# Hybrid decoder layer, router and end of the program: contiguous token gather, filler products in TensorE's waits, last expert group reordered, norm folded into a Tanh scale

## Time and profile before

| what | value |
|---|---|
| device time, median of 3 | 743.82 us (743.32 to 745.43) |
| time of the profiled execution | 743.77 us |
| span of its trace | 741.9 us |
| PE busy | 657.4 us (89%) |
| DVE busy / ACT busy | 232.0 / 137.1 us |
| router logits of q = 1 ready | 449.6 us |
| first gate and up product starts / ends | 467.5 / 474.6 us |
| last gate and up product starts / last down product starts / ends | 669.9 / 688.5 / 692.2 us |
| gate product of the last stage | 704.8 to 732.5 us |

### The profile page before, as it was taken

One profiled execution on the slowest core, in us unless ns is written; L12 is line 12 of the kernel. 1 busy time (PEld: TensorE's weight loads), 2 busy tenths in 40 slices (PEclk: granted clock), 3 DMA queues, 4 the chain that ended last, 5 costly groups with the idle time before them and its releaser, 6 DMA issues.

```text
span 741.9 us, 8295 instructions
## 1 busy us (share of the span) xinstructions
PE 657.4 (89%) x3495; PEld 456.3 (62%) x3495; DVE 232.0 (31%) x510; ACT 137.1 (18%) x336; POOL 13.1 (2%) x18
## 2 busy tenths in 40 slices
PE   3999999999999999999999986978868769878894
PEld 2588878855878888888888445625425344352342
DVE  2006345444567634454211134202102101011323
ACT  3014122222231141212000020111010010110304
POOL 1000000000111101000000000000000000000000
PEclk9999999999999999999999995989989998998998
DMA  8963373242433056063198873399999999999101
GB/s 257 338 166 110 114 263 143 92 158 94 106 114 114 1 116 226 0 227 114 26 345 311 344 267 153 137 423 423 421 418 424 420 421 421 420 422 404 61 0 57
DMA packets 63038, 168.22 MB, mean 227 GB/s; under 512 B 22334, under 2 KB 27928, under 8 KB 50584
## 3 DMA queue, kind: packets, MB, share of 16 engines
q1 hardware_dynamic: 63000, 167.68, 60.3%
HBM read 166.62 MB, written 1.05 MB: 226 GB/s over the span
## 4 chain that ended last, share of the span: by engine, by line
PE 70%; DMA 19%; SPq 5%; DVE 3%; ACT 2%; issue 1%; DVEq 0%; ACTq 0%
PE ps L585 68%; DMA s_wslot<-w_exp_up 12%; DMA s_work<-w_exp_up 3%; DMA s_segments<-w_exp_up 2%; SPq L469 2%; DMA s_cst<-cst 1%; PE ps L659 1%; SPq L521 1%; SPq L522 1%; ACT s_xn L1139 1%; SPq L480 0%; SPq L496 0%; ACT L1143 0%; ACT s_work L1181 0%; DVE s_x L1868 0%
## 5 line engine op out<-in xcount | busy, mean ns | idle before, releaser
L585 PE MATMUL ps<-s_hT,s_wslot 128*128 128x256 f32 (+1 forms) x976 | 211.6, 384 | 4.0 <-DMA s_wslot<-w_in 3.4
L585 PEld LDWEIGHTS ps<-s_hT,s_wslot 128*128 128x128 f32 (+1 forms) x976 | 178.8, 188 | 30.3 <-DMA s_wslot<-w_in 3.7
L585 PE MATMUL ps<-s_work 128*32 128x512 f32 (+9 forms) x288 | 79.7, 460 | 7.5 <-DMA s_wslot<-w_exp_up 5.0
L585 PE MATMUL ps<-s_wslot,s_work 128*32 128x512 f32 (+1 forms) x368 | 69.2, 618 | 14.7 <-DMA s_wslot<-w_exp_up 6.6
L585 PE MATMUL ps<-s_wslot,s_hT 128*128 128x512 f32 (+1 forms) x224 | 68.0, 460 | 0.1
L585 PEld LDWEIGHTS ps<-s_work,s_xn 128*128 128x128 f32 x256 | 61.9, 334 | 4.1 <-issue 2.3
L585 PE MATMUL ps<-s_work,s_xn 128*128 128x128 f32 x256 | 61.6, 401 | 1.0 <-DVE s_work L1848 1.0
L585 PE MATMUL ps<-s_segments,s_work 128*32 128x512 f32 (+2 forms) x144 | 55.7, 536 | 6.8 <-DMA s_wslot<-w_exp_up 6.8
L585 PEld LDWEIGHTS ps<-s_wslot,s_hT 128*128 128x128 f32 x224 | 35.3, 192 | 29.3 <-issue 28.8
L585 PEld LDWEIGHTS ps<-s_wslot,s_work 128*32 128x32 f32 x368 | 19.5, 119 | 38.7 <-issue 37.5
L585 PE MATMUL ps<-s_yT_a,s_work 128*128 128x512 f32 x64 | 31.5, 617 | 10.4 <-DVE s_x L1868 9.2
(11 more groups left out here) (299 smaller groups left out, 678.6 us busy)
## 6 DMA issues: line engine op xcount, KB each, us to landing
s_wslot<-w_in SPq DMA_DIRECT2D x12, 2048.0 KB, 8.3
s_wslot<-w_exp_gate SPq DMA_DIRECT2D x19, 1024.0 KB, 12.6
s_wslot<-w_exp_up SPq DMA_DIRECT2D x19, 1024.0 KB, 14.6
s_wslot<-w_exp_down SPq DMA_DIRECT2D x19, 1024.0 KB, 11.8
s_work<-w_exp_gate SPq DMA_DIRECT2D x7, 1024.0 KB, 13.1
s_work<-w_exp_up SPq DMA_DIRECT2D x7, 1024.0 KB, 14.4
s_work<-w_exp_down SPq DMA_DIRECT2D x7, 1024.0 KB, 11.9
s_segments<-w_exp_gate SPq DMA_DIRECT2D x6, 1024.0 KB, 12.2
```

The source lines that it names most:

```text
L585: return pe.matmul(out, lhsT, rhs, start=start, stop=stop, skip_group_check=True)
```

```diff
...
+        PLE_TILES = [(0, 0, 0, 512, 2), (0, 1, 0, 512, 3), (1, 0, 0, 512, 0), (1, 1, 0, 256, 1), (1, 1, 256, 256, 6)]
...
-            for q in range(QT):
-                sp.wait_ge(out_done, q + 1)
-                sp.dma_start(out_dram[:, q, :], xnv[:, q, :]).then_inc(o_dma, 16)
-            sp.wait_ge(o_dma, 32)
+            for k, (q, d0, d1) in enumerate(((0, 0, D), (1, 0, 512), (1, 512, D))):
+                sp.wait_ge(out_done[k], 1)
+                sp.dma_start(out_dram[:, q, d0:d1], xnv[:, q, d0:d1]).then_inc(o_dma, 16)
+            sp.wait_ge(o_dma, 48)
 
 
         @block.tensor
@@ -586,13 +598,24 @@
 
             def norm_T(m, q):
 
-                pe.wait_ge(xn_done, 2 * m + q + 1)
+                if m != 1:
+                    pe.wait_ge(xn_done, q + 1 if m == 0 else 2 + q + 1)
                 for half in range(2):
+                    if m == 1:
+                        pe.wait_ge(xc_done, 2 * q + half + 1)
                     for i in range(4):
                         c = 4 * half + i
-
-                        src = xnv[:, q, c:D:KD] if m == 1 else xnv[:, q, c * P:(c + 1) * P]
+                        src = xnv[:, q, c * P:(c + 1) * P]
                         last = pe.transpose(ps[:, 2 * q + half, i * P:(i + 1) * P], src, ident)
+                    last.then_inc(xT_done, 1)
+
+            def x3_T(q):
+
+                for half in range(2):
+                    pe.wait_ge(x3_half, 2 * q + half + 1)
+                    for i in range(4):
+                        c = 4 * half + i
+                        last = pe.transpose(ps[:, 2 * (1 - q) + half, i * P:(i + 1) * P], xv[:, q, c * P:(c + 1) * P], ident)
                     last.then_inc(xT_done, 1)
...
+            def keep_clock(n):
+
+                for _ in range(n):
+                    mm(ps[:, 0, :], ident, cst[:, 0:512], True, True)
+
             pe.wait_ge(ld_moe, 16 * 5)
             wrv = wr.rearrange("p (c n) -> p c n", c=KD)
             for q in range(QT):
+                if q == 0:
+                    pe.wait_ge(hT_done, 6)
                 if q == 1:
+                    keep_clock(1)
                     pe.wait_ge(ple_Tc, 1)
                     norm_T(1, 1)
-                pe.wait_ge(hT_done, 4 + 2 * q + 2)
                 for c in range(KD):
+                    if q and c == 0:
+                        pe.wait_ge(hT_done, 7)
+                    if q and c == 4:
+                        pe.wait_ge(hT_act, 1)
                     last = mm(ps[:, 4, 64 * q:64 * q + 36], hTv[:, c, q * P:(q + 1) * P], wrv[:, c, :], c == 0, c == KD - 1)
             last.then_inc(rt_done, 1)
 
 
+            keep_clock(5)
             pe.wait_ge(m_mask, 1)
-            mm(ps[:, 4, 0:32], strict, mask[:, 0, :], True, True)
-            mm(ps[:, 4, 32:64], strict, mask[:, 1, :], True, False)
-            mm(ps[:, 4, 32:64], ones, mask[:, 0, :], False, True)
-            mm(ps[:, 4, 64:96], ones, mask[:, 0, :], True, False)
-            mm(ps[:, 4, 64:96], ones, mask[:, 1, :], False, True).then_inc(m_pos, 1)
+            mm(ps[:, 6, 0:32], strict, mask[:, 0, :], True, True)
+            mm(ps[:, 6, 32:64], strict, mask[:, 1, :], True, False)
+            mm(ps[:, 6, 32:64], ones, mask[:, 0, :], False, True).then_inc(m_pos, 1)
+            mm(ps[:, 7, 0:32], ones, mask[:, 0, :], True, False)
+            mm(ps[:, 7, 0:32], ones, mask[:, 1, :], False, True).then_inc(m_cnt, 1)
+            keep_clock(1)
 
             def gather(k, first=False):
 
                 pe.wait_ge(m_S, k + 1)
-                if not first:
-                    pe.wait_ge(m_Gc, k)
-                for c in range(KD):
-                    for q in range(QT):
-                        last = mm(ps[:, 4 + c // 4, (c % 4) * P:(c % 4 + 1) * P], xnv[:, q, c:D:KD],
-                                  onehot[:, q * P:(q + 1) * P], q == 0, q == 1)
-                last.then_inc(m_G, 1)
+                for half in range(2):
+                    if not first:
+                        pe.wait_ge(m_Gc, 2 * k - 1 + half)
+                    for c in range(4 * half, 4 * half + 4):
+                        for q in range(QT):
+                            last = mm(ps[:, 4 + half, (c % 4) * P:(c % 4 + 1) * P], xnv[:, q, c * P:(c + 1) * P],
+                                      onehot[:, q * P:(q + 1) * P], q == 0, q == 1)
+                    last.then_inc(m_G, 1)
...
             def gate_up(k):
 
-                pe.wait_ge(m_Gc, k + 1)
                 pe.wait_ge(ld_gu[k % 2], 128 * (k // 2 + 1))
                 w = [e_slot[(4 * k + i) % NSLOT][:, 0:4096].rearrange("p (b c n) -> p b c n", b=2, c=KD) for i in range(4)]
                 for c in range(KD):
+                    if c % 4 == 0:
+                        pe.wait_ge(m_Gc, 2 * k + 1 + c // 4)
                     for i in range(4):
                         r = slice(CAP * i, CAP * (i + 1))
                         last = mm(ps[r, k % 2, :], gath[:, c, r], w[i][:, :, c, :], c == 0, c == KD - 1)
...
+                    if dh == 0 and k == QUADS - 1:
+                        last.then_inc(down_half, 1)
                 last.then_inc(down_done, 1)
...
+            def scatter_open(q):
+
+                k = QUADS - 2
+                if q == 0:
+                    pe.wait_ge(m_y, k + 1)
+                    pe.wait_ge(m_STc, k + 1)
+                else:
+                    pe.wait_ge(ple_pc, 1)
+                for dh in range(2):
+                    mm(ps[:, 6 - 2 * q + dh, :], scat[:, q, :], ys[:, dh * 512:(dh + 1) * 512], True, False)
+
+            def scatter_close(q):
+
+                pe.wait_ge(m_STc, QUADS)
+                for dh in range(2):
+                    pe.wait_ge(m_y, QUADS + dh)
+                    mm(ps[:, 6 - 2 * q + dh, :], scat_last[:, q, :], ys_last[:, dh * 512:(dh + 1) * 512], False,
+                       True).then_inc(sc_last, 1)
+
+            def scatter_matrix_last():
+
+                pe.wait_ge(m_Sw, QUADS)
+                pe.wait_ge(a_Tc, QUADS - 1)
+                for q in range(QT):
+                    last = pe.transpose(ps[:, 0, q * P:(q + 1) * P], onehot_w[:, q * P:(q + 1) * P], ident)
+                last.then_inc(m_ST, 1)
+
...
             gather(0, first=True)
-            for k in range(QUADS):
+            for k in range(QUADS - 1):
                 gate_up(k)
                 if k >= 1:
                     scatter(k - 1, 0)
                     scatter(k - 1, 1)
-                if k < QUADS - 1:
-                    gather(k + 1)
-                else:
-                    pe.wait_ge(ple_Tc, 1)
-                    pe.wait_ge(ld_ple, 16)
-                    pe.wait_ge(m_Gc, QUADS)
-                    ple_proj(0)
+                gather(k + 1)
                 scatter_matrix(k, first=k == 0)
                 act_T(k)
                 down(k)
-            scatter(QUADS - 1, 0)
-            scatter(QUADS - 1, 1, own_banks=False)
-
-
+            pe.wait_ge(ple_Tc, 1)
+            pe.wait_ge(ld_ple, 16)
+            pe.wait_ge(m_Gc, 2 * QUADS)
+            ple_proj(0)
+            pe.wait_ge(acc_done, 2 * (QUADS - 2))
+            pe.wait_ge(m_STc, QUADS - 1)
+            ple_proj(1)
+            scatter_matrix_last()
             pe.wait_ge(over_ready, 1)
             n_over = pe.value_load(over[0:1, 15:16], min_val=0, max_val=MAX_OVER)
+            gate_up(QUADS - 1)
+            pe.wait_ge(ple_pc, 2)
+            scatter_open(0)
+            act_T(QUADS - 1)
+            down(QUADS - 1)
...
+            scatter_open(1)
+            scatter_close(0)
+            x3_T(0)
+            scatter_close(1)
+            for k, (q, dh, o, n, bank) in enumerate(PLE_TILES):
+                if k == 1:
+                    x3_T(1)
+                pe.wait_ge(ld_pg[dh], 16)
+                w = w_ple_gate[dh]
+                for c in range(KD):
+                    if c % 4 == 0:
+                        pe.wait_ge(hT_done, 7 + 2 * q + 1 + c // 4)
+                    last = mm(ps[:, bank, o:o + n], hTv[:, c, q * P:(q + 1) * P], w[:, c, o:o + n], c == 0, c == KD - 1)
+                last.then_inc(ple_g, 1)
...
+                if m == 1:
+                    for dh in range(2):
+                        k = 2 * q + dh
+                        act.wait_ge(x2_done, k + 1)
+                        A(xnv[:, q, dh * 512:(dh + 1) * 512], xv[:, q, dh * 512:(dh + 1) * 512], ACT.Square, scale=D ** -0.5,
+                          accum_out=ssq2[:, k:k + 1]).then_inc(ssq_done, 1)
+                        act.wait_ge(ssq_done, 2 + k + 1)
+                    act.wait_ge(sum_done, q + 1)
+                    A(rms[:, q:q + 1], ssq2[:, k:k + 1], ACT.Sqrt, bias=sum2q[:, q:q + 1]).then_inc(rms_done, 1)
+                    return
...
+            act.wait_ge(xT_done, 8)
+            cp(hTv[:, 4:8, P:2 * P], ps[:, 3, :].rearrange("p (c t) -> p c t", c=4)).then_inc(hT_act, 1)
...
+            def ple_copy(q):
+                act.wait_ge(ple_p, q + 1)
+                for dh in range(2):
```

(208 more changed lines are left out.)

68 lines of the change are left out of this document (30 added, 38 removed).

## The result

The changed kernel takes 719.27 us (median of 4 runs, 718.21 to 721.64) against 744.36 us (4 runs, 743.32 to 745.43) for the kernel before: a ratio of 0.9666, 95% interval 0.9645 to 0.9688. The trace spans 716.5 us instead of 741.9, which is 25.4 us less.

The account below looks back on a forecast made before the run. It took the time as bound by expert transfers that wait for the first gate and up product, then a serial tail: 743.8 - 10 (router) - 16 (end) = about 718 us, 8 in 10 between 713 and 725.

Parts of the forecast that it names:

- Router: Stage ahead of the first gate and up product: contiguous weights, held clock and shorter chains save about 10 us.
- start of the last add of x2 to the logits of q = 1: Router stage: norm, transposes and logits of q = 1 by halves at full clock give about 3 us.
- VectorE chain to the mask: Router stage: the shorter DVE chain saves 0.9 us.
- mask products: Router stage: these products save 1.3 us.
- first gather and copies: Router stage: 32 contiguous entries take about 3.9 instead of 7.87 us, saving 4; half-wise copies save another 1.
- The stream hands it on: Expert transfers wait for the first gate and up product, so the router's saving comes off the whole stream.
- Down product at the landing of its weights: End: last down product starts once its weights land, near 680.5 instead of 688.5, saving 8 us.
- Tail: Behind the last down product: 6 us saved before the gate product, transposes cost 1 in it, 3 saved after.
- The other side: Clock falls anyway, gather takes 7.3 us, projections delay the last gate and up product: about 746 us; slower 0.02.

## Why the prediction was right

**The main cause.** The gain of 25.1 us (25.4 between the traces) has two parts. The router stage, from the start of the last add that makes x2 to the end of the first gate and up product, lasts 24.6 us instead of 34.6, and the expert transfers, which stand still until its first gate and up product is done and then run at 421 GB/s without a gap, hand this on to everything behind. The end gives 16.4 us more: 8.7 ahead of the last down product, 6.0 between its start and the gate product and 2.5 behind the gate product, less 0.8 in it. The trace after had lost 0.9 before the router. With the new end on the old router stage the kernel took 732.14 us (ratio 0.9833), with the new router on the old end 735.18 us (0.9859), with both 719.27 us (0.9666): 12.4 and 10.5 us alone, 24.9 together. The 2 us between are within the noise of these ratios; that the parts share something is read from the stretches below.

**Router, forecast 10 us: measured 10.0.** The terms, from the two traces:

| term | before, us | after, us | forecast | measured |
|---|---|---|---|---|
| start of the last add of x2 to the logits of q = 1 | 9.6 | 7.2 | about 3 | 2.4 |
| VectorE chain to the mask | 5.4 | 4.6 | 0.9 | 0.9 |
| mask products | 2.4 | 1.0 | 1.3 | 1.4 |
| positions and first one-hot | 1.0 | 1.1 | none | -0.1 |
| first gather and copies, to the gate and up product | 9.0 | 3.7 | 4 + 1 | 5.4 |

The prediction's reading, that the stride and not the clock bound the gather, held: with the stride put back and the fillers (the constant products of `keep_clock`) left in, ten gather entries took 2 us at a granted clock of 1.00, as they had at 0.50 and 1.00 before. It also said that contiguous weights make the gather depend on the clock. That held too: without fillers the contiguous gather began at a clock of 0.50 and took 5.86 us, with them 3.73. Only two of the causes were taken out one by one: the stride alone made the router stage 3.9 us longer, the missing fillers alone 3.5. The shorter VectorE chain and the waits by halves are read from the two traces.

Two terms missed their size by about half a us each, one down and one up, so that the sum of 10.2 came out at 10.0; that this is so exact is luck. For the first term, about 3 us, the prediction said nothing of what the reordering costs: it moved the stride instead of removing it, as VectorE now reads every eighth element. The two halves of the norm took 2.21 us, and 1.42 us with the natural order put back; a norm in one piece had taken 1.28. That this is the missing 0.6 us is not shown: with the natural order back, and the transposes waiting for both halves, the stretch took 7.1 us, and 7.2 in the changed kernel.

The cost of the stride agrees with the Trainium skill, "SBUF — State Buffer", section "Door 1: The DMA port swizzle", which says that SBUF is read in lines of 16 bytes and that an access which crosses to a new line each time pays for it, so four f32 are the limit of a free stride. Here the step is 32 bytes; the measured costs are 7.64 against 3.73 us for weight reads and 1.42 against 2.21 us for VectorE.

**The stream hands it on, forecast one for one: true.** The prediction said that what the router saves comes off the whole stream. The last gate and up product starts 9.2 us earlier (660.66 against 669.89), the first ends 9.1 us earlier (465.50 against 474.59), which is the router's 10.0 less the 0.9 lost ahead of it. That loss lies in unchanged code: the first projections took 23.25 us instead of 21.57, and the granted clock was 0.50 from 34 to 36 us, where it was 1.00 before.

**Down product at the landing of its weights, forecast 8 us: measured 8.7, but for more reasons than were named.** The prediction placed the start of the last down product at the landing of its weights, 10 us behind the landing for the last gate and up product (9.95 measured, 660.66 to 670.61), and credited the new order alone. The landing does end the last wait in the changed kernel, by 0.3 us only: the activations that the product reads are ready at 670.28, the weights at 670.61. TensorE's work has to fit in front, and it fits only with the contiguous gather. With the old router and the new end the last down product started 12.8 us later while the stream was 9.2 us later; 4.3 us of extra products ahead of the last gather alone moved it by 3.6 us. With the stride alone put back it came 4.4 us later beyond the router's share, of which 1.6 us came with a lower clock in the second-last gate and up product. So the contiguous gather counts a second time, at the end: it is 3.9 us shorter (3.73 instead of 7.64), of which idle time would have hidden 1.2. About 3.5 of the 8.7 us belong to both parts together. The prediction did not ask whether TensorE's work fits in front of the landing, and with the old gather it would not have; that its 8 us came out all the same is luck. The new order itself is needed as well: with the last gate and up product ahead of the projections, the last down product came 19.7 us after it instead of 10.1.

**Tail, forecast 6 - 1 + 3: measured 6.0 - 0.8 + 2.5.** From the start of the last down product to the end pass 45.7 to 45.8 us in all six kernels with the new end and 53.4 us in both with the old one, so this gain belongs to the new end, whatever the router. What each of its parts gives is read from the two traces and was not taken apart by a run. From the end of the last down product to the gate product pass 6.6 us instead of 12.6. The old chain had two scatters, two squares of 1.1 us, a table load of 1.28 and the norm in front of the transposes; the new one transposes x3 half by half and brings the reciprocal RMS in as the scale of the Tanh, so squares, roots and table load run beside the gate product. The last 2.5 us are the half-wide last tile, its table load, which runs beside VectorE's update, and the last scaling, which VectorE and ScalarE share (0.75 us instead of 1.28).

**The other side, forecast at 746 us** (the clock falls in spite of the fillers, these delay the mask products, and the gather runs at half clock). Its first step is real. In one trace with the same router code the clock fell although the fillers ran; they took 7.30 instead of 4.54 us and the router stage was 2.9 us longer. What did not follow is the rest: even then the gather ran at full clock in 3.73 us, and 7.1 of the router's 10.0 us stayed. Against the kernel without fillers, whose router stage is 3.5 us longer, 0.6 us of gain were left in that trace, so what the fillers give is not certain in each execution.

The Trainium skill, "TensorE: Matmul & The Clock Gate", section "What's actually happening", says that the number of products run at the low clock, counted from the start of a kernel, differs between executions of that kernel. The traces here show such a spread later in the program: five equal fillers behind the same router code took 4.54 us in two traces, 6.24 in a third and 7.30 in a fourth.

## What to carry to other kernels

Where a stream of transfers waits for one early product, count every microsecond ahead of that product in full; but at the end of the stream look again at which of two things, the landing or the compute in front of the last consumer, is later, since a change that looks neutral inside a transfer-bound loop can decide there. If a matrix is the weight operand of many products, write it once in the order in which they read it, and compare what the writer pays (0.8 us here for one tile) with what each reader saves (3.9 us for each gather, which count only where no transfer hides them: at the first and the last of eight). Constant products that keep the clock up help in full only if they end before the work that waits behind them, even at half speed.

## What the runs showed of the hardware

- A weight read with a step of 32 bytes took 0.24 us an entry (32 entries in 7.64 to 7.87 us), and ten entries fitted into 2 us at either clock level; contiguous it took 0.117 us at 2.4 GHz and 0.227 at 1.2 (16 entries in 1.87 and 3.63 us).
- VectorE's scalar_tensor_tensor on 128x512 f32 took 1.15 us with two inputs read at that step, 0.75 with contiguous ones.
- The granted clock is not the same function of the program in each execution: with the same instructions up to there it stayed at 1.00 in one trace through the router and was 0.50 from about 447 to 454 us in another.
